# Pair adds on VectorE ahead of the combining matmuls, and a last norm by chunks of 128 tokens

## The chip, the cores and the metric

The kernel runs on one core of a Trainium2 chip. The metric is the device time of one execution in microseconds (us). Before the change three runs took 2816.64, 2818.56 and 2826.01 us; the median is 2818.56.

## The reference

Two transformer blocks follow one another over 512 tokens of width 1024, all in float32. The first is a two-layer hybrid of gated delta rule, latent attention and a linear recurrence. The second is one layer of attention and retention, and then a mixture of 64 experts, of which every token is sent to 8. Only the end of the second block is touched by the change:

```
x   = x + g2[:, None] * ffn_x          # ffn_x: shared expert + the sum of 8 weighted expert rows of each token
out = rmsnorm_2(x, final_norm_g)       # x * rsqrt(mean(x*x) + 1e-6) * gain, over the 1024 channels of a token
```

For each token the eight expert rows, already weighted, are summed, scaled channel by channel with the gate `g2`, and added to the residual. Then each token is divided by its root mean square and multiplied by a gain for each channel.

## The kernel before

Activations are kept transposed. `xT` holds the residual as 128 partitions x 8 blocks of channels (`k`, `KD` = 8) x 512 tokens, and tokens are taken in four chunks of 128 (`c`, `CH` = 4). The function `experts` (line 1853) does the routing, the loop over blocks of expert rows, and the tail. In the loop each block's result is scattered to a table in DRAM, `rows`, which has eight rows of 1024 for each token.

The tail begins when the last scatter has landed. Every engine has its own program, in an order written out by hand, and they are tied together by semaphores.

SP (line 1992 on) loads the table back. A chunk is 128 tokens x 8 rows x 1024; it goes in two loads of 2 MB, the lower and the upper 512 columns (line 1998). There are three buffers of one chunk each (`yt`, over the weights' memory), so the loads of chunks 0 to 2 are issued one after another, and those of chunk 3 wait until the matmuls of chunk 0 are done (`acc_mm`). Last come four stores of `out`, each of two blocks of channels for all 512 tokens, once VectorE has written them (`fin_v`, line 2003).

PE (line 2141 on) sums and transposes in one step. For each block of 128 channels it multiplies the eight row blocks of 128 x 128 with the identity and accumulates them in one PSUM region, so that the eight rows of a token are added and turned at once (line 2150). That is 8 x 8 matmuls for a chunk, 256 in all; the profile has two records for each f32 matmul. The first four blocks of channels wait for the chunk's first load, the other four for its second. Two pairs of PSUM banks alternate between chunks. Behind all chunks PE takes the column sums of the squares (line 2155), and, when VectorE has the reciprocals, spreads them over the partitions with four products (`norm_rows`, line 1262, called from line 2158).

VectorE multiplies each block with the gate and adds it to `xT`, four blocks behind four blocks of matmuls (line 2485). ScalarE squares a chunk when all eight blocks of it are added (line 2239), and VectorE sums the squares over the blocks (`sum_squares`, line 2478), one chunk behind. After the last chunk there is one root on ScalarE (line 2241), one reciprocal (line 2492) and eight scalings of 128 x 512 (line 2495), each a block of channels for all tokens.

## Time and profile before

| what | us |
|---|---|
| median of three runs | 2818.56 |
| lowest and highest run | 2816.64, 2826.01 |
| the profiled execution's own time | 2823.97 |
| its span in the profile | 2822.1 |
| PE busy | 2601.9 (92%) |
| VectorE (DVE) busy | 1284.6 (46%) |
| ScalarE (ACT) busy | 943.2 (33%) |
| GpSimd (POOL) busy | 341.9 (12%) |

The profile comes from one execution. Its span runs from the first to the last instruction that the profiler saw; the execution's own time is a little longer. PE is the matrix engine, PEld its weight loads, DVE is VectorE, ACT is ScalarE, POOL is GpSimd and SP the engine that issues most of the transfers. "L2150" is line 2150 of the kernel. A row of a timeline or of the chain gives the start and the duration in us from the span's start. The granted clock (PEclk) is the share of full speed that PE was given: 1.00 is 2.4 GHz, 0.50 is 1.2 GHz.

### The profile page before, as it was taken

Reading aid. Unit: us, or ns where it says so; the run is one execution under the profiler, and the core shown is the slowest. Engines: PE = TensorE matmul, PEld = TensorE weight load, DVE = VectorE, ACT = ScalarE, POOL = GpSimd, SP = SyncE. Lnnn points to the kernel's source line nnn. Section 1 sums busy time; section 2 is a strip of 40 time slices with the busy share of each in tenths; the row PEclk is TensorE's granted clock in tenths of the full one; section 3 lists DMA queues with packets and bytes.
Section 4 is the critical chain, followed back from the end, with each engine's and each line's share of the span. In section 5 each row is a group of like instructions: output and inputs, shape, how many; then the busy total and the mean of one; then the engine's idle time right before and its main releaser. Section 6 shows DMA issues by size and latency. Waiting matters only on the chain. (4 is left out here: it accounts for less than half of the span.)

```text
span 2822.1 us, 30139 instructions
## 1 busy us (share of the span) xinstructions
PE 2601.9 (92%) x10110; PEld 1629.7 (58%) x10110; DVE 1284.6 (46%) x2141; ACT 943.2 (33%) x1515; POOL 341.9 (12%) x352
## 2 busy tenths in 40 slices
PE   6798999999679999999969998996899999999978
PEld 3456754458445675444745444354566667676657
DVE  4564212453365431045342227423766666666633
ACT  3201223323220112233230205101166666666630
POOL 0000000220000000021000000000133333333420
PEclk9799999999789999999979998896999999999989
DMA  3240112102133101120221210012589999999955
GB/s 140 110 152 31 38 45 75 60 16 75 70 112 134 60 31 52 60 75 1 90 99 52 67 45 0 0 38 83 215 319 356 360 353 346 359 359 354 367 196 194
DMA packets 83092, 394.23 MB, mean 140 GB/s; under 512 B 18480, under 2 KB 18608, under 8 KB 64688
## 3 DMA queue, kind: packets, MB, share of 16 engines
q1 hardware_dynamic: 63120, 359.29, 34.2%
q0 software_dynamic: 19872, 33.60, 3.1%
q8 instruction: 63, 1.03, 0.1%
q14 instruction: 37, 0.30, 0.0%
HBM read 391.77 MB, written 39.85 MB: 153 GB/s over the span
## 5 line engine op out<-in xcount | busy, mean ns | idle before, releaser
L397 PE MATMUL bank<-hT,ring 128*128 128x512 f32 x1216 | 550.8, 610 | 7.4 <-DMA ring<-in_stream 5.2
L397 PEld LDWEIGHTS bank<-hT,ring 128*128 128x128 f32 x1216 | 234.7, 197 | 288.7 <-issue 286.6
L2424 DVE TENSOR_TENSOR weights_low<-expert_weights,weights_high 128x1024 fp32r<-128x1024 f32 x272 | 327.6, 1225 | 159.2 <-ACT weights_high L2176 158.9
L2176 ACT ACTIVATE weights_high<-expert_weights 128x1024 fp32r<-128x1024 f32 x272 | 288.1, 1060 | 125.8 <-PE ps L2087 104.1
L2108 PE MATMUL ps<-expert_weights,gT 128*128 128x512 f32 x544 | 246.1, 595 | 1.5 <-ACT gT L2192 1.5
L2085 PE MATMUL ps<-weights_high,xb_parts 128*128 128x512 f32 x544 | 243.2, 447 | 3.1 <-DVE xb_parts L2430 3.1
L2086 PE MATMUL ps<-weights_low,xb_parts 128*128 128x512 f32 x544 | 216.2, 397 | 0.0
L2087 PE MATMUL ps<-weights_high,xb_parts 128*128 128x512 f32 x544 | 216.2, 397 | 0.0
L2254 POOL COPY toki<-tok_all 128x1 int32 (+1 forms) x70 | 82.0, 1172 | 677.3 <-DVE tok_all L2419 672.2
L2108 PEld LDWEIGHTS ps<-expert_weights,gT 128*128 128x128 f32 x544 | 98.1, 190 | 100.2 <-issue 98.4
L1448 PE MATMUL ps<-hT,ring 128*128 128x512 f32 (+1 forms) x352 | 133.2, 536 | 0.0
L2085 PEld LDWEIGHTS ps<-weights_high,xb_parts 128*128 128x128 f32 x544 | 103.0, 189 | 41.2 <-DVE weights_low L2424 15.5
L2086 PEld LDWEIGHTS ps<-weights_low,xb_parts 128*128 128x128 f32 x544 | 103.0, 189 | 37.6 <-issue 15.8
L2087 PEld LDWEIGHTS ps<-weights_high,xb_parts 128*128 128x128 f32 x544 | 102.8, 189 | 25.2
L2270 POOL DMA_INDIRECT expert_rows<-y,sdst x68 | 70.1, 1031 | 384.8 <-ACT y L2199 367.3
L1186 POOL TENSOR_TENSOR sm<-sm,CST 128x4 f32<-128x4 f32 x8 | 8.1, 1014 | 887.0 <-DVE sm L1048 887.0
L2199 ACT ACTIVATE y<-ps 128x512 f32<-128x512 f32 x136 | 81.3, 598 | 90.0 <-PE ps L2108 87.9
L2257 POOL DMA_INDIRECT xb<-h2rows,toki x70 | 98.4, 1406 | 59.6 <-POOL toki L2254 57.1
L1448 PEld LDWEIGHTS ps<-hT,ring 128*128 128x128 f32 x352 | 67.1, 191 | 66.0 <-issue 62.4
L657 PE MATMUL bank<-mixed_low,wsplit 128*128 128x512 f32 x256 | 101.3, 396 | 0.0
L2430 DVE TENSOR_TENSOR xb_parts<-ps,xb_parts 128x512 fp32r<-128x512 f32 x136 | 87.6, 686 | 16.4 <-ACT xb_parts L2181 14.7
L1158 DVE TENSOR_TENSOR wsplit<-ring,wsplit 128x1024 fp32r<-128x1024 f32 x32 | 39.8, 1250 | 108.4 <-ACT wsplit L864 108.4
(464 smaller groups left out, 3981.9 us busy)
## 6 DMA issues: line engine op xcount, KB each, us to landing
expert_weights<-in_expert_up SPq DMA_DIRECT2D x68, 2048.0 KB, 11.6
ring<-in_stream SPq DMA_DIRECT2D x160, 512.0 KB, 3.5
expert_weights<-in_expert_down SPq DMA_DIRECT2D x68, 1024.0 KB, 7.0
lat<-in_ada SPq DMA_DIRECT2D x48, 512.0 KB, 3.8
expert_weights<-expert_rows SPq DMA_DIRECT2D x8, 2048.0 KB, 20.0
expert_weights<-in_stream SPq DMA_DIRECT2D x6, 512.0 KB, 6.8
arena<-in_const SPq DMA_DIRECT2D x1, 2432.0 KB, 14.1
xT<-in_x SPq DMA_DIRECT2D x2, 1024.0 KB, 6.1
```

The source lines that it names most:

```text
L397: last = mm(b[:], w[:, k * P:(k + 1) * P], hT[:, k, :], start=(k == 0), stop=(k == KD - 1))
L657: mm(bank[o % 2][:], wh[:, c], ml, start=False, stop=False)
L1448: last = mm(bank[u % 2][:, 0:n], w[:, k * P:(k + 1) * P], hT[:, k, a:a + n], start=(k == 0), stop=(k == KD - 1))
L2085: mm(bank[3 + b], xhl[:, 0, k, :], hup[:, cols], start=(k == 0), stop=False)
L2086: mm(bank[3 + b], xhl[:, 0, k, :], lup[:, u % UN, cols], start=False, stop=False)
L2087: last = mm(bank[3 + b], xhl[:, 1, k, :], hup[:, cols], start=False, stop=(k == KD - 1))
L2108: last = mm(bank[6 + half], gT[:, b, k, :], wdn[:, u % UN, k * D + half * 512:k * D + half * 512 + 512], start=(k == 0), stop=(k == 1))
L2176: af(hup[:, cols], wup[:, u % UN, cols], ACT.Copy).then_inc(s["hup_a"], 1)
L2254: nc.gpsimd.tensor_copy(toki[:, b:b + 1], column(tok_all, i, u)).then_inc(s["tok_p"], 1)
L2257: nc.gpsimd.indirect_dma_start(out=xb[:, b, :], out_offset=None, in_=h2rows, in_offset=bass.IndirectOffsetOnAxis(ap=toki[:, b:b + 1], axis=0),
L2424: v.tensor_tensor(lup[:, u % UN, cols], wup[:, u % UN, cols], hup[:, cols], ALU.subtract).then_inc(s["lup_v"], 1)
L2430: v.tensor_tensor(xhl[:, 1, ks, :], bank4[1 + half], xhl[:, 0, ks, :], ALU.subtract).then_inc(s["xt_v"], 1)
```

## The change

PE adds only four blocks instead of eight. Ahead of that, VectorE adds rows 4 to 7 of each token to rows 0 to 3, in place, one operation of 128 x 2048 for each load, as soon as the load has landed (`pairs`); PE waits for it (`pair_v`) instead of the load.

The last norm is taken chunk by chunk: column sum, root, reciprocal, row product, scaling and store each go over 128 tokens instead of 512. The row product of a chunk goes to a bank of its own (`ROW_BANK`). A store now holds all eight blocks of channels of one chunk, in runs of 128 elements where there were runs of 512. The order of PE, ScalarE and VectorE is written out by hand again.

```diff
+        ROW_BANK = (3, 4, 0, 3)
...
-                for k in range(0, KD, 2):
-                    sp.wait_ge(s["fin_v"], k + 2)
-                    sp.dma_start(out.rearrange("p (k n) -> p k n", k=KD)[:, k:k + 2, :], h2T[:, k:k + 2, :]
-                                 ).then_inc(s["out_done"], 16)
-                sp.wait_ge(s["out_done"], 16 * KD // 2)
+                for c in range(CH):
+                    sp.wait_ge(s["fin_v"], KD * (c + 1))
+                    sp.dma_start(out.rearrange("p (k n) -> p k n", k=KD)[:, :, c * P:(c + 1) * P],
+                                 h2T[:, :, c * P:(c + 1) * P]).then_inc(s["out_done"], 16)
+                sp.wait_ge(s["out_done"], 16 * CH)
...
-                for c in range(CH):
+                def combine(c):
...
-                            pe.wait_ge(rows_in[2 * c + k // (KD // 2)], 16)
-                        for m in range(TOPK):
+                            pe.wait_ge(s["pair_v"], 2 * c + k // (KD // 2) + 1)
+                        for m in range(TOPK // 2):
...
+                def column_sum(c):
                     pe.wait_ge(s["fsum_v"], c + 1)
...
+                def row(c):
+                    pe.wait_ge(s["norm_rec"], c + 1)
+                    if c == 3:
+                        pe.wait_ge(s["fin_v"], KD)
+                    mm(bank[ROW_BANK[c]][:, 0:P], hr[:, c:c + 1].to_broadcast([P, P]), ident, start=True, stop=True
+                       ).then_inc(s["norm_row"], 1)
+
+                combine(0)
+                combine(1)
+                column_sum(0)
+                combine(2)
+                row(0)
+                column_sum(1)
+                combine(3)
+                row(1)
+                column_sum(2)
+                row(2)
+                column_sum(3)
+                row(3)
...
-                act.wait_ge(s["norm_sum"], 1)
-                af(hs[:, 0:CH], bank[7][:, 0:CH], ACT.Sqrt, bias=epsc, scale=1.0 / D).then_inc(s["norm_sqrt"], 1)
+                    act.wait_ge(s["norm_sum"], c + 1)
+                    af(hs[:, c:c + 1], bank[7][:, c:c + 1], ACT.Sqrt, bias=epsc, scale=1.0 / D).then_inc(s["norm_sqrt"], 1)
...
+                def pairs(c, half):
+                    dve.wait_ge(rows_in[2 * c + half], 16)
+                    y8 = yt(c).rearrange("p (m n) -> p m n", m=TOPK)[:, :, half * 512:half * 512 + 512]
+                    step("pair_v", v.tensor_tensor(y8[:, 0:4, :], y8[:, 0:4, :], y8[:, 4:8, :], ALU.add))
...
+                def scaled(c):
+                    dve.wait_ge(s["norm_row"], c + 1)
+                    at = slice(c * P, (c + 1) * P)
+                    for k in range(KD):
+                        step("fin_v", v.scalar_tensor_tensor(h2T[:, k, at], xT[:, k, at], fn[:, k:k + 1], bank[ROW_BANK[c]][:, 0:P],
+                                                             ALU.mult, ALU.mult))
+
+                pairs(0, 0)
+                pairs(0, 1)
+                pairs(1, 0)
+                add_rows(0)
+                pairs(1, 1)
+                sum_squares(0)
+                pairs(2, 0)
+                add_rows(1)
+                recip(0)
+                pairs(2, 1)
+                sum_squares(1)
+                pairs(3, 0)
+                add_rows(2)
+                recip(1)
+                pairs(3, 1)
+                scaled(0)
+                sum_squares(2)
+                scaled(1)
+                recip(2)
+                add_rows(3)
+                sum_squares(3)
+                scaled(2)
+                recip(3)
+                scaled(3)
```

`add_rows(c)` is the loop of eight adds from before, for one chunk, and `recip(c)` waits for the root of chunk `c` and takes the reciprocal of one column.

## Rows read from the trace of the kernel before

**Rows 1.** Chain of waits, in order of time: start, us, engine and line.

```profile
2734.99 9.60 DMA expert_weights<-expert_rows
...
2744.73 60.27 PE ps L2150 x512
...
2805.02 1.12 DVE xT L2485 x4
2806.15 3.60 DVE y L2478 x2
...
2809.79 0.60 PE ps L2155 x2
...
2810.42 0.27 ACT hs L2241
...
2810.71 0.19 DVE hr L2492
...
2810.94 2.09 PE ps L1262 x8
...
2814.47 3.95 DVE hT L2495 x6
```

**Rows 2.** DMA issues of the whole span: operation, count, KB each, median us to landing.

```profile
out<-hT SPq DMA_DIRECT2D x4, 512.0 KB, 3.0
```

**Rows 3.** Timeline of VectorE: start, us, line, count, idle time before.

```profile
2755.00 1.12 DVE L2485 SCALAR_TENSOR_TENSOR xT<-ps,mod,xT 128x128 f32<-128x128 f32 x4 [32.90 <-PE ps L2150]
```

**Rows 4.** Windows: length, busy us of five engines, PEclk, DMA share, GB/s.

```profile
2746.00:2748.00 2.00, 2.00 (x11) 2.00 (x11) 0.00 (x0) 0.00 (x0) 0.00 (x0) 0.50 1.05 394
2752.00:2754.00 2.00, 2.00 (x20) 2.00 (x19) 0.00 (x0) 0.00 (x0) 0.00 (x0) 1.00 1.04 386
2780.00:2782.00 2.00, 2.00 (x20) 2.00 (x20) 0.00 (x0) 0.00 (x0) 0.00 (x0) 1.00 0.71 262
2782.00:2784.00 2.00, 2.00 (x20) 2.00 (x20) 0.42 (x2) 0.00 (x0) 0.00 (x0) 1.00 0.06 25
```

**Rows 5.** Line 1998 in 2766 to 2768: the eighth load alone.

```profile
L1998 SPq DMA_DIRECT2D expert_weights<-expert_rows x1: 5294/5294/5294, 2764.3 to 2764.3; - x1
...
DMA to landing us min/median/max: 19.6/19.6/19.6
```

**Rows 6.** Groups by line and form: count, busy us, mean ns, idle before.

```profile
L2424 DVE TENSOR_TENSOR weights_low<-expert_weights,weights_high 128x1024 fp32r<-128x1024 f32 x272 | 327.6, 1225 | 159.2 <-ACT weights_high L2176 158.9
L2430 DVE TENSOR_TENSOR xb_parts<-ps,xb_parts 128x512 fp32r<-128x512 f32 x136 | 87.6, 686 | 16.4 <-ACT xb_parts L2181 14.7
...
L1113 DVE TENSOR_TENSOR arena<-arena 128x512 f32<-128x512 f32 x8 | 7.6, 956 | 0.3
...
L2478 DVE TENSOR_REDUCE y<-xb 128x128 f32<-128x1024 f32 x4 | 7.6, 1913 | 0.0
L2239 ACT ACTIVATE xb<-xT 128x1024 f32<-128x1024 f32 x4 | 4.2, 1057 | 72.2 <-DVE xT L2485 72.2
```

**Rows 7.** The page's span in 40 equal slices: GB/s that the DMAs moved.

```profile
GB/s 140 110 152 31 38 45 75 60 16 75 70 112 134 60 31 52 60 75 1 90 99 52 67 45 0 0 38 83 215 319 356 360 353 346 359 359 354 367 196 194
```

**Rows 8.** DMA: queue in 2735 to 2785 (packets, MB, share); an issue.

```profile
q1 hardware_dynamic: 8320, 16.78, 92.3%
...
col<-in_cols SPq DMA_DIRECT2D x2, 55.0 KB, 2.0
```

**Rows 9.** Timeline of ScalarE: root, squares, root.

```profile
1451.05 0.30 ACT L1589 ACTIVATE sm<-sm,CST 128x4 f32<-128x4 f32 x1 [2.77 <-DVE sm L1703]
1451.25 1.01 ACT L1594 ACTIVATE tmp<-dv 128x256 f32<-128x256 f32 x3
...
1463.89 0.26 ACT L1596 ACTIVATE sm<-ps,CST 128x2 f32<-128x2 f32 x1 [1.71 <-PE ps L1270]
```

**Rows 10.** Windows of patchy PE work in the second block and the routing.

```profile
1922.00:1936.00 14.00, 9.47 (x32) 6.38 (x32) 7.21 (x12) 6.53 (x10) 0.00 (x0) 0.50 0.16 65
2001.00:2012.00 11.00, 6.47 (x36) 5.54 (x34) 10.69 (x14) 3.90 (x4) 0.00 (x0) 1.00 1.02 430
```

More of the change, by code:

```diff
@@ L2147, in _ @@
                         if k % (KD // 2) == 0:
-                            pe.wait_ge(rows_in[2 * c + k // (KD // 2)], 16)
-                        for m in range(TOPK):
+                            pe.wait_ge(s["pair_v"], 2 * c + k // (KD // 2) + 1)
+                        for m in range(TOPK // 2):
                             last = mm(bank4[1 + 4 * (c % 2) + k // 4][:, k % 4, :], yt(c)[:, m * D + k * P:m * D + (k + 1) * P], ident,
-                                      start=(m == 0), stop=(m == TOPK - 1))
+                                      start=(m == 0), stop=(m == TOPK // 2 - 1))
                         last.then_inc(s["acc_mm"], 1)
-                for c in range(CH):
+                def column_sum(c):
                     pe.wait_ge(s["fsum_v"], c + 1)
-                    last = mm(bank[7][:, c:c + 1], fsum[:, c * P:(c + 1) * P], one, start=True, stop=True)
-                last.then_inc(s["norm_sum"], 1)
-                pe.wait_ge(s["norm_rec"], 1)
-                norm_rows(pe, nc, s, bank, ident, 0, hr, CH, 3)
+                    mm(bank[7][:, c:c + 1], fsum[:, c * P:(c + 1) * P], one, start=True, stop=True).then_inc(s["norm_sum"], 1)
+                def row(c):
[16 more added lines that the diff above has]
+                row(3)
             @block.scalar
@@ L2479, in sum_squares, with add_rows @@
                                     ).then_inc(s["fsum_v"], 1)
-                for c in range(CH):
+                def pairs(c, half):
+                    dve.wait_ge(rows_in[2 * c + half], 16)
+                    y8 = yt(c).rearrange("p (m n) -> p m n", m=TOPK)[:, :, half * 512:half * 512 + 512]
+                    step("pair_v", v.tensor_tensor(y8[:, 0:4, :], y8[:, 0:4, :], y8[:, 4:8, :], ALU.add))
+                def add_rows(c):
                     for k in range(KD):
@@ L2487, in _, with recip @@
                                                               ALU.add))
-                    if c:
-                        sum_squares(c - 1)
-                sum_squares(CH - 1)
-                dve.wait_ge(s["norm_sqrt"], 1)
-                v.reciprocal(hr[:, 0:CH], hs[:, 0:CH]).then_inc(s["norm_rec"], 1)
-                dve.wait_ge(s["norm_row"], 1)
-                for k in range(KD):
-                    step("fin_v", v.scalar_tensor_tensor(h2T[:, k, :], xT[:, k, :], fn[:, k:k + 1], bank[3], ALU.mult, ALU.mult))
+                def recip(c):
+                    dve.wait_ge(s["norm_sqrt"], c + 1)
+                    v.reciprocal(hr[:, c:c + 1], hs[:, c:c + 1]).then_inc(s["norm_rec"], 1)
+                def scaled(c):
[28 more added lines that the diff above has]
+                scaled(3)
         nc.all_engine_barrier()
```

2 lines of the change are left out of this document (1 added, 1 removed).

## The prediction

> **What bounds the kernel now.** The page was read first, then the chain of waits in order of time, then the tail (everything from 2734.99 us) engine by engine. The page gives PE 92% of the span, but the change touches only the tail, so the share says nothing about it. The chain shows what does [rows 1]: the first load of expert rows is issued at 2734.99 and lands 9.60 us later; then one unbroken piece of PE, the 512 records of the combining matmuls, from 2744.73 to 2805.00; then add, sums, column sum, root, row products and scaling, one after another, to 2818.42. The last store lands 3.0 us after its issue at 2818.4, at 2821.4 [rows 2], and the span ends 0.7 later, at 2822.1. In these 60 us PE is the engine that ends last: VectorE's groups of four adds start every 7.15 us ((2805.02 - 2755.00) / 7) [rows 1, 3], which is 64 records for half a chunk, while the eight loads pass at some 390 GB/s [rows 4], 2.1 MB in 5.4 us. The loads run ahead: the eighth is issued at 2764.29 and lands 19.6 later, at 2783.9 [rows 5], and the traffic dies away there, from 262 GB/s to 25. So 21 us lie between the last landing and the last combining matmul.
>
> **The change part by part.** *Half the matmuls.* Four per block of 128 instead of eight: 32 records for half a chunk, 3.6 us at the clock's upper level [rows 1, 3], 7.15 at the lower, where the granted clock is half [rows 4]. 128 of 256 matmuls go, 28.6 us of PE work, but not all of it is gained: PE is now faster than a load (3.6 against 5.4), so the loads become the bound and the end hangs on the last landing.
>
> *Eight pair adds.* Each adds 128x2048 to 128x2048, both in SBUF, and stands between a landing and its matmuls. The trace has no f32 add of that size. 128x1024 takes 1225 ns and 128x512 686 (the latter partly from PSUM), so 1.05 ns an element, and 1225 + 1024 x 1.05 gives 2.3 us [rows 6]. Bounds: not below 1.2 (the half-size row), and 3.8 if the slowest add of 512 (956 ns) is taken four times. I take 2.3: the 1225 row is the nearest in size, and it ran under loads at 346 to 367 GB/s (the eight slices ahead of the last two [rows 7]). VectorE's work for a chunk: two pair adds 4.6, two groups of adds 2.2 [rows 1], sum of squares 1.9 [rows 6], reciprocal 0.2 [rows 1], together 8.9 against 10.8 for two loads. It keeps up, so pair adds 1 to 7 cost nothing beyond the landings; with 3.8 each a chunk is 11.9 and VectorE is 1 us late in each, 4 to 5 in all. PE starts at 2746.9 with the clock down, and has 1.8 us of slack in each half to make that up before the eighth.
>
> Is VectorE free at the last landing? Loads land about 5.4 apart, the seventh near 2778.5. The pair add of 3's first half ends at 2780.8; the adds of chunk 2 (whose matmuls end near 2779.1) at 2783.0; the reciprocal of chunk 1 at 2783.2. Yes, with 0.7 to spare.
>
> *From the last landing to the end.* 2783.9; pair add 2.3: 2786.2; sixteen matmuls 3.6: 2789.8. Queued behind them on PE is the row product of chunk 1, 0.5 (eight records took 2.09 [rows 1], two are one product): 2790.3. VectorE meanwhile scales chunk 0 (eight operations on 128x128 from PSUM, 2.2 like the adds) and sums chunk 2 (1.95): 2790.35. Now the order written for VectorE matters: scaling of chunk 1 waits for that row product and stands ahead of chunk 3's adds. Scaling 2.2: 2792.5; reciprocal 0.2: 2792.7; adds of chunk 3 2.2: 2794.9; ScalarE's square 1.1 [rows 6]: 2796.0; sum 1.95: 2798.0; scaling of chunk 2 2.2: 2800.2 (the column sum, 0.6, and the root, 0.3, of chunk 3 lie beside it [rows 1]); reciprocal 0.2: 2800.4; row product 0.55: 2800.9; scaling of chunk 3 2.2: 2803.1; ten hand-overs at 0.03: 2803.4. Store 3.0 + 0.5: 2806.9; end 0.7: 2807.6. From the last combining matmul to the end this is 17.8 us, against 17.1 now (2805.0 to 2822.1): by this sum the chunked norm earns nothing, because two scalings stand on the path in place of the wide ones that it removes. The gain is the matmuls' end, 2805.0 to 2789.8 = 15.2, less 0.7.
>
> *The stores.* Four, as before, 512 KB each, but in runs of 128 elements (512 bytes) where there were runs of 2 KB. The first three are issued at about 2788, 2793 and 2800 and lie under other work. For the last: the 2 KB runs of the loads cost 89 ns each (92.3% of 16 engines' 50 us over 8,320 packets [rows 8]). If a run costs by its size, nothing is added to 3.0; if each costs as much as one of 2 KB, 64 runs an engine take 5.7 instead of 1.4, plus 4.3. The nearest row, 55 KB in runs of 440 bytes, landed in 2.0 [rows 8], under the 3.0 of the 2 KB runs, so I stay near the lower end: plus 0.5. The Trainium skill (DMA: Bandwidth & Descriptors, section Why small descriptors are slow (HBM only)) states a fixed overhead of about 3 cycles for each packet beside its 32-byte beats; by that, as an estimate, four runs of 512 bytes take 76 beats where one of 2 KB takes 67, plus 0.2 us. No row here has runs of exactly 512 bytes.
>
> *Moved or added at nothing.* ScalarE's root of a chunk now stands ahead of the next chunk's square, and its column sum behind the next chunk's matmuls on PE; that square needs the same matmuls, by way of the adds, so nothing is later for it. PE's new wait for a pair add has only matmuls of that same half behind it; VectorE's wait for a landing has the adds and sums of earlier chunks behind it, which are due later by the list above. The fourth chunk's two loads now wait for a matmul group that ends near 2756 instead of 2762; SP is still blocked in the sixth load's issue and the queues are full, so they land when they did. If that cover were gone, at most 6 us would be won. Four roots instead of one: a square between roots needs no new function table; in the second block a root, squares and a root follow each other with no load between them [rows 9]; if each switch cost one load of 1.28 us, the one behind chunk 3's square would still lie beside the sum of squares.
>
> **The rivals.** *The clock falls between the halves.* PE will work 3.6 of each 5.4 us, 66%. The trace has both outcomes for such patchy work: 68% busy over 14 us at the lower level throughout, and 59% over 11 us at the upper [rows 10]. It falls to half here after the 14.5 us wait and is up again by 2752, after 7 us of unbroken work [rows 4]. If it is down for the last half, 7.15 instead of 3.6: 3.6 later, span 2811.2, 2807.7 on the scale of the median. Against its lasting: at the lower level a half takes longer than a load, PE no longer waits, and unbroken work raises it again.
>
> *Lower level for all eight halves.* From 2746.9, 8 x 7.15 = 57.2 end at 2804.1, and 17.8 behind them make 2821.9: no change, 2818.4. The Trainium skill (TensorE: Matmul & The Clock Gate, section Loop structure matters more than you think) warns of just this nest, a wait for a transfer ahead of each batch of matmuls, as the one that lets PE go cold. What the unbroken 2744.73 to 2805.00 shows of the rise speaks against it.
>
> *Runs of 512 bytes cost like 2 KB.* Store 2, issued at 2800.2, then holds the queues to 2807.5, the last one to 2813.2; span 2813.9, gain 8.2, 2810.4. For it only that the trace has no such store.
>
> *VectorE becomes the bound, and the kernel is slower.* All its work in the tail is 8 pair adds and 4 x (2.2 + 1.95 + 0.2 + 2.2) = 26.2 us. With a pair add of p it ends, with 1.7 of waits and 4.5 for store, hand-overs and end, at 2744.6 + 26.2 + 1.7 + 4.5 + 8p = 2777.0 + 8p. It loses from p = 5.6 us on, and is 0.3% slower at 6.7; p = 7 gives 2833.0, 2829.5 on the median's scale. For it: in-place writes at three streams under full loads, which the trace doesn't show at this size. Against: the 1225 ns row ran under loads too.
>
> **How the numbers follow.** The profiled execution took 2823.97 us, 1.87 around its span; the three runs' median is 2818.56, 5.4 lower. The sum's 14.5 off the span gives 2809.5 for that execution and 2818.56 - 14.5 = 2804.1 for the median. Chances: the forecast 0.72; clock down in the last half 0.15; down throughout 0.03; dear runs 0.05; VectorE the bound 0.05. Range: 2800 if the pair add is at its lower bound (1.1 earlier), the last load drains by 2781.5 (2.4 earlier) and the runs cost nothing extra (0.5); 2811 takes in the clock's case and the dear runs. About 0.3%, 8.5 us, is what a measurement of this kernel can tell from no change, so faster means below 2810.1. Faster: nearly all of the forecast's chance and most of the clock's, 0.80; within: what is left of these, the lower level throughout and the dear runs, 0.15; slower 0.05.
>
> **What would show it.** Landings unchanged, the last near 2783.9 of the span; pair adds of about 2.3 us; the last combining matmul near 2790 and VectorE's adds of chunk 3 starting about 3 us later, behind a scaling; 17 to 18 us from there to the end. Wrong would be: pair adds over 3.8, PE busy without a gap at the lower level, landings moved by more than 2 us, a last store over 4.5 us, or function table loads between squares and roots.

## The result: 2800.37 us, 15 us from the tail and some more from ahead of it

Five runs of the changed kernel took 2797.54 to 2803.33 us, median 2800.37; the kernel before took 2816.15 to 2826.01, median 2818.56, in the five runs beside them. The ratio is 0.9931, 95% interval [0.9914, 0.9948], which puts it at 2799.1 us on the scale of the median before: 5.0 us under the forecast of 2804.1 and just under the low end of the range. When both kernels were run again side by side, the ratio was 0.9916 [0.9892, 0.9941]. One run of a later kernel, `padded`, took 6748.94 us, more than twice as long as its eleven others, and is left out of the tables below.

The profiled execution took 2800.66 us, its span 2798.8, against 2822.1 before. The page of the changed kernel:

```profile
span 2798.8 us, 29666 instructions
...
PE 2564.8 (92%) x9854; PEld 1597.1 (57%) x9854; DVE 1306.0 (47%) x2176; ACT 944.5 (34%) x1518; POOL 341.9 (12%) x352
```

256 records of PE are gone and 21.4 us of VectorE's work have come. The list of the changed kernel's DMA issues (count, KB each, median us to landing) answers [rows 2]: a store lands 3.5 us after its issue instead of 3.0.

```profile
out<-hT SPq DMA_DIRECT2D x4, 512.0 KB, 3.5
```

The chain that ends last, in order of time (start, us, what), answers [rows 1]:

```profile
2726.68 0.64 SPq L1999
...
2756.07 19.61 DMA expert_weights<-expert_rows
...
2775.71 2.30 DVE expert_weights L2503
...
2778.05 3.84 PE ps L2151 x32
2781.89 0.24 PE ps L2163 x2
...
2782.15 2.16 DVE hT L2521 x8
2784.31 0.07 DVE hr L2515
2784.38 2.07 DVE xT L2509 x8
...
2786.47 1.06 ACT xb L2258
...
2787.56 1.87 DVE y L2497
2789.43 2.06 DVE hT L2521 x8
...
2791.62 0.81 PE ps L2163 x2
...
2792.45 0.35 DVE hT L2521
```

To compare it with [rows 1], count from the first load's issue, which is at 2726.68 here and at 2734.99 there. Call that stretch, from the first load's issue to the end of the span, the tail: 2822.1 - 2734.99 = 87.1 us before, 2798.8 - 2726.68 = 72.1 after. The unbroken 60 us of PE are gone from the chain. In their place stands a landing at 49.0, followed by one pair add, one half of matmuls and VectorE's queue. So the tail gave 15.0 us. The other 8.3 us between the two profiles lie in work that the change doesn't touch: the first load is issued that much earlier. Both parts are followed below.

PE's timeline (start, us, count, idle before) shows the halves of 32 records, and VectorE's group by form the pair add, a term that [rows 6] could only bound:

```profile
2738.82 9.17 PE L2151 MATMUL ps<-CST,expert_weights 128*128 128x128 f32 x64 [16.92 <-DVE expert_weights L2503]
2749.57 3.84 PE L2151 MATMUL ps<-CST,expert_weights 128*128 128x128 f32 x32 [1.58 <-DVE expert_weights L2503]
2756.53 5.23 PE L2151 MATMUL ps<-CST,expert_weights 128*128 128x128 f32 x32 [3.12 <-DVE expert_weights L2503]
...
2778.05 3.84 PE L2151 MATMUL ps<-CST,expert_weights 128*128 128x128 f32 x32 [1.35 <-DVE expert_weights L2503]
```

```profile
L2503 DVE TENSOR_TENSOR expert_weights<-expert_weights 128x2048 f32<-128x2048 f32 x8 | 18.3, 2292 | 35.9 <-DMA expert_weights<-expert_rows 35.9
```

PE now waits before every half but the second, and VectorE waits 35.9 us for landings. The windows of the changed kernel (PEclk, DMA share and GB/s are the last three columns) answer [rows 4]: the traffic dies away at the last landing, as it did; the clock is down when PE begins, and once more in the fourth half.

```profile
2738.00:2740.00 2.00, 1.18 (x5) 1.21 (x6) 0.67 (x1) 0.00 (x0) 0.00 (x0) 0.50 1.05 387
...
2756.50:2761.70 5.20, 5.17 (x34) 5.17 (x34) 3.88 (x2) 0.00 (x0) 0.00 (x0) 0.71 1.05 388
...
2773.00:2775.00 2.00, 2.00 (x19) 2.00 (x20) 1.89 (x9) 0.15 (x1) 0.00 (x0) 1.00 0.21 78
2775.00:2777.00 2.00, 1.71 (x16) 1.51 (x14) 1.29 (x1) 0.91 (x1) 0.00 (x0) 1.00 0.01 2
```

### The profile page after: what moved, and what is told of

It reads as the page before. It is cut to its first block and busy times, and to the rows that moved or that the text cites. A ratio compares the mean times of both kernels' runs of the same rounds, so it can differ in the third digit from the quotient of the medians.

```text
span 2798.8 us, 29666 instructions
## 1 busy us (share of the span) xinstructions
PE 2564.8 (92%) x9854; PEld 1597.1 (57%) x9854; DVE 1306.0 (47%) x2176; ACT 944.5 (34%) x1518; POOL 341.9 (12%) x352
## 5 line engine op out<-in xcount | busy, mean ns | idle before, releaser
L2087 PEld LDWEIGHTS ps<-weights_low,xb_parts 128*128 128x128 f32 x544 | 102.9, 189 | 37.6 <-issue 15.8
L2449 DVE TENSOR_TENSOR xb_parts<-ps,xb_parts 128x512 fp32r<-128x512 f32 x136 | 87.7, 687 | 16.2 <-ACT xb_parts L2200 14.5
```

The costliest lines, as they stand in the source:

```text
L2087: mm(bank[3 + b], xhl[:, 0, k, :], lup[:, u % UN, cols], start=False, stop=False)
L2449: v.tensor_tensor(xhl[:, 1, ks, :], bank4[1 + half], xhl[:, 0, ks, :], ALU.subtract).then_inc(s["xt_v"], 1)
```

## Experiments on the tail

The theory: the pair adds gave all of the tail's 15.0 us, because the last landing took PE's place as what sets the end; the chunked norm gave nothing. The rival: the norm has its share. In each experiment the tail is read from the profile, since a whole time also holds what lies ahead of it.

**The same two kernels again**, and **one half of the change each**. `pairs_only` keeps the wide norm; `chunks_only` keeps eight matmuls to a block.

```diff
 pairs_only, against the changed kernel
-                combine(0)
...
-                row(3)
+                for c in range(CH):
+                    combine(c)
+                for c in range(CH):
+                    pe.wait_ge(s["fsum_v"], c + 1)
...
+                norm_rows(pe, nc, s, bank, ident, 0, hr, CH, 3)
```

```diff
 chunks_only, against the changed kernel
-                            pe.wait_ge(s["pair_v"], 2 * c + k // (KD // 2) + 1)
-                        for m in range(TOPK // 2):
+                            pe.wait_ge(rows_in[2 * c + k // (KD // 2)], 16)
+                        for m in range(TOPK):
...
-                pairs(0, 0)
...
-                pairs(3, 1)
```

> The changed kernel once more, nothing edited. Two numbers are read: the tail, from the issue of the first load of expert rows to the end of the span (87.1 us before, 72.1 after the change), and what lies ahead of it (2735.0 and 2726.7 in the two profiled executions). Theory: the change moves the tail alone, by 15.0, and what lies ahead differs from execution to execution with the moments at which PE's clock is granted. Then the tail is 72.1 within 0.3, the stretch ahead comes out anywhere from 2726 to 2735, and the ratio of the times is nearer to 0.9947 (15.0 of 2818.6) than to 0.9931, say 0.9935 to 0.996. Rival: the smaller program also runs faster ahead of the tail, by 3 to 5 us, and the stretch ahead is again near 2727 with a ratio of 0.993.

> The kernel before against itself, nothing edited. Theory: tail 87.1 within 0.3, the stretch ahead between 2726 and 2735, the ratio 1.000 within 0.0018, which is the size of what a comparison of equal kernels leaves. Rival (the stretch ahead belongs to the program): again 2735 within 1 us.

> The pair adds and half the matmuls alone; norm, scaling and stores as before the change, over all 512 tokens at the end. Theory (the chunked norm earns nothing): from the last combining matmul, 55.2 us into the tail as in the changed kernel, follow adds 1.1, square 1.1, sum 1.9, column sums 0.6, root 0.3, reciprocal 0.2, row products 2.1, eight wide scalings 5.4, store 3.0, end 0.7: tail 71.6, the same as the changed kernel's 72.1 within 1 us; ratio to before 0.9945. Rival (the chunks carry part of the gain): the tail is 75 or more.

> The norm, scaling and store by chunks alone; PE adds eight blocks as before, waiting for the loads themselves. Theory: PE is the bound, its last combining matmul comes 70.0 us into the tail as before, and behind it the same steps as in the changed kernel take 16.9: tail 86.9, no change, ratio 1.000 within 0.002. Rival (the chunks carry part of the gain): the tail is 84 or less.

| kernel | median us | ratio to before | tail |
|---|---|---|---|
| changed, again | 2799.04 | 0.9916 [0.9892, 0.9941] | 72.05 |
| before, again | 2820.52 | 0.9993 [0.9976, 1.001] | 87.2 |
| pairs only | 2801.86 | 0.9927 [0.9901, 0.9953] | 71.3 |
| chunks only | 2821.45 | 1.0 [0.9984, 1.0016] | 87.6 |

The two kernels run again repeat their tails to 0.1 us. The pair adds alone give 15.8 us of the tail, the chunked norm alone costs 0.5. For the whole time the theory of `a_again` missed: the ratio is 0.9916 where it had 0.9935 to 0.996, and the first load is again issued early, at 2726.25, as its rival had it. The rival of `b_again`, 2735 again, missed too: 2726.51. PE's timeline of the kernel with pair adds alone, and then that of the kernel with chunks alone:

```profile
2779.42 3.84 PE L2151 MATMUL ps<-CST,expert_weights 128*128 128x128 f32 x32 [1.35 <-DVE expert_weights L2499]
2783.09 0.73 PE L2170 MATMUL ps<-CST,y 128*128 128x1 f32 x6
2787.47 0.38 PE L2170 MATMUL ps<-CST,y 128*128 128x1 f32 x2 [3.65 <-DVE y L2493]
```

```profile
2788.19 14.54 PE L2151 MATMUL ps<-CST,expert_weights 128*128 128x128 f32 x128
```

With pairs alone, PE waits for each half as in the changed kernel. With chunks alone it runs 128 records without a gap, as it did before.

**Where the tail's end is bound.** Three kernels take one suspect each. `no_add` has no pair adds and the loads whole, so the sum of rows 4 to 7 is left out; `half_loads` leaves out the loading of these rows too; `double_seven` gives VectorE a second add of the same size ahead of the first seven.

```diff
 no_add, against the changed kernel
-                            pe.wait_ge(s["pair_v"], 2 * c + k // (KD // 2) + 1)
+                            pe.wait_ge(rows_in[2 * c + k // (KD // 2)], 16)
-                pairs(0, 0)
...
-                pairs(3, 1)
 half_loads, besides
-                        sp.dma_start(yt(c).rearrange("p (k n) -> p k n", k=TOPK)[:, :, cols],
+                        sp.dma_start(yt(c).rearrange("p (k n) -> p k n", k=TOPK)[:, 0:TOPK // 2, cols],
...
-                                     rows[c * P * TOPK:(c + 1) * P * TOPK, cols].rearrange("(p k) n -> p k n", k=TOPK)
+                                     rows[c * P * TOPK:(c + 1) * P * TOPK, cols].rearrange("(p k) n -> p k n", k=TOPK)[:, 0:TOPK // 2, :]
 double_seven
+                    if (c, half) != (3, 1):
...
+                        step("twice_v", v.tensor_tensor(xb[:, 2:4, :].rearrange("p a (m n) -> p (a m) n", n=512), y8[:, 0:4, :], y8[:, 4:8, :],
+                                                        ALU.add))
```

> The changed kernel without the pair adds: TensorE combines only rows 0 to 3 of each token's eight, straight after the load (the sum of rows 4 to 7 is left out); the loads are as large as before. Theory (the loads' landings set the end, VectorE adds only its own 2.3 us behind the last): last landing 49.0 us after the first issue as before, last combining matmul at 49.0 + 3.84 = 52.9 instead of 55.2, the stretch from the first issue to the end 72.1 - 2.3 = 69.8 us, or down to 67.6 if the scaling of chunk 1, which now finds VectorE free, leaves the way too. Rival (VectorE's reading and writing of the landed rows slows the loads): the last landing comes some us earlier than 49.0 and the stretch is under 67 us.

> As the kernel without the pair adds, and rows 4 to 7 are not loaded either (their sum is left out), so the eight loads move 8 MB in place of 16 MB. Theory (in the changed kernel the loads pace the combining, TensorE's 3.84 us for a half of a chunk stand against 5.4 us from landing to landing): now TensorE is the pace: first landing at about 7 us, eight halves of 3.84 us and some 1.8 us for a lower clock in the first: the last combining matmul ends at 39 to 40 us after the first issue, the stretch to the end is 54 to 57 us. Rival (the loads' time goes by something else than their size, so that the landings stay at 49.0): 67 to 70 us.

> The changed kernel with a second pair add of the same size, into a scratch tile that nothing reads, ahead of each of the first seven pair adds. What it tells: how much room VectorE has, which decided between the forecast and its rival with VectorE as the bound. From the first landing (9.7 us after the first issue) to the last (49.0) there are 39.3 us; VectorE's work in them becomes 7 times 4.6 for the pair adds, 3 times 2.15 for the adds of rows, 2 times 1.9 for the sums and 0.4: 42.9 us. Theory (VectorE becomes the bound when its own work exceeds the landings' pace): it is late by 3.6 us or more at the last landing, a stretch from the first issue to the end of 75.5 to 78 us. Rival (the waits between the loads take it all): 72.1 to 73 us.

`no_add`: tail 2800.0 - 2730.03 = 70.0. The last half starts 49.2 us after the first load's issue, straight at its landing, and ends at 53.0 (PE's timeline):

```profile
2779.22 3.84 PE L2151 MATMUL ps<-CST,expert_weights 128*128 128x128 f32 x32 [1.41 <-DMA expert_weights<-expert_rows]
```

So a landing doesn't move when VectorE leaves the rows alone, and the pair adds cost only the last one's 2.2 us. `half_loads`: tail 2773.6 - 2719.83 = 53.8, just under the theory's 54 to 57. PE's timeline has no wait for a landing left in it after the first:

```profile
2725.63 16.03 PE L2151 MATMUL ps<-CST,expert_weights 128*128 128x128 f32 x128 [10.58 <-DMA expert_weights<-expert_rows]
...
2741.64 7.39 PE L2151 MATMUL ps<-CST,expert_weights 128*128 128x128 f32 x64
...
2749.24 7.39 PE L2151 MATMUL ps<-CST,expert_weights 128*128 128x128 f32 x64
```

The loads are what sets the pace in the changed kernel, and PE would be next. `double_seven`: tail 2798.1 - 2722.05 = 76.05, in the theory's 75.5 to 78. VectorE's timeline has no wait left near the end, and the eighth pair add starts at 53.0 instead of 49.0:

```profile
2768.48 2.28 DVE L2506 TENSOR_TENSOR xb<-expert_weights 128x2048 f32<-128x2048 f32 x1
2770.68 2.28 DVE L2508 TENSOR_TENSOR expert_weights<-expert_weights 128x2048 f32<-128x2048 f32 x1
2772.88 2.15 DVE L2514 SCALAR_TENSOR_TENSOR xT<-ps,mod,xT 128x128 f32<-128x128 f32 x8
2774.95 0.15 DVE L2520 RECIPROCAL hr<-hs 128x1 f32<-128x1 f32 x1
2775.02 2.27 DVE L2508 TENSOR_TENSOR expert_weights<-expert_weights 128x2048 f32<-128x2048 f32 x1
```

With pair adds at twice their cost, VectorE is 4.0 us late: the rival of VectorE as the bound was real as a mechanism, and still far from turning the gain into a loss. The whole time of this run, 2800.02 us, shows none of that, because its first load happened to be issued 4.6 us earlier than in the changed kernel's profile.

**Getting more out of the tail.** `order` takes the scaling of chunk 1 out of the way of chunk 3's adds; `quarters` is `pairs_only` with the last load, its pair add and the wait of its matmuls cut in two; `order_quarters` is both.

```diff
 order, against the changed kernel: PE
-                row(1)
                 column_sum(2)
+                row(1)
                 row(2)
 VectorE
                 pairs(3, 1)
-                scaled(0)
                 sum_squares(2)
-                scaled(1)
-                recip(2)
+                scaled(0)
                 add_rows(3)
+                recip(2)
+                scaled(1, range(0, 3))
                 sum_squares(3)
+                scaled(1, range(3, KD))
+                recip(3)
                 scaled(2)
-                recip(3)
                 scaled(3)
```

```diff
 quarters, against pairs_only
-                    for half in range(2):
+                    for half in range(2 if c < 3 else 3):
                         cols = slice(half * (D // 2), (half + 1) * (D // 2))
+                        if c == 3 and half:
+                            cols = slice(512 + (half - 1) * 256, 512 + half * 256)
...
+                        elif c == 3 and k == 6:
+                            pe.wait_ge(s["pair_v"], 2 * CH + 1)
```

> The changed kernel with VectorE's and TensorE's last steps in another order: the scaling of chunk 1 is split in 3 and 5 blocks around the sum of chunk 3's squares, the adds of chunk 3 no longer wait behind the scaling of chunk 1, and the column sum of chunk 2 is ahead of the row of chunk 1. Theory (behind the last matmul VectorE is the queue: 16.9 us, of which 2.16 are the scaling of chunk 1 that runs ahead of the adds of chunk 3 only because of the order): 1.4 to 2.0 us less, a stretch from the first load's issue to the end of 70.1 to 70.7 us instead of 72.1. Rival (the waits for TensorE's and ScalarE's small steps fill the room): 72 to 72.5. Time: about 2797.5 by the theory, 2799 to 2800 by the rival.

> Pair adds with the wide last norm, and the last of the eight loads cut into two of 256 columns, each with its own pair add and two output blocks of matmuls. Theory (the last load's landing and what is queued behind it set the end): in the changed kernel the last landing is 49.0 us after the first load's issue, then 2.3 for the pair add and 3.8 for the matmuls. In quarters the first half of that add and of the matmuls lies ahead of the last landing, so 1.15 and 1.9 go: the last combining matmul ends at 55.2 - 3.1 = 52.1 us after the first issue instead of 55.2, and the stretch from the first issue to the end is 71.3 - 3.1 = 68.2 us instead of the 71.3 of the kernel with pair adds and the wide norm. Rival (the smaller transfers cost as much as they give, 1024-byte runs instead of 2048): 70 to 71.3. The time is about 2797.5 if the stretch ahead of the first load is as in the other kernels with pair adds (2726 to 2728), 2802 if it is as in the kernel before (2731).

> The kernel with the better order of VectorE's and TensorE's last steps (69.8 us from the first load to the end) together with the last load cut into two of 256 columns (which moved the last combining matmul from 55.0 to 53.4 us after the first load, where TensorE's two last halves, 7.7 us behind the seventh pair add, are the limit). Theory (the two gains add, since one lies ahead of the last matmul and the other behind it): 53.4 + 14.8 = 68.2 us from the first load to the end, a time of 2796 to 2797 with 2726.5 to 2727 ahead of it. Rival (VectorE's smaller last steps come to lie in one another's way): 69.5 to 70 us.

| kernel | median us | ratio to before | tail | last matmul's end after the first load |
|---|---|---|---|---|
| order | 2796.04 | 0.9915 [0.9892, 0.9937] | 69.8 | 55.0 |
| quarters | 2800.85 | 0.9918 [0.9896, 0.9941] | 70.0 | 53.4 |
| order and quarters | 2799.65 | 0.9917 [0.9903, 0.9931] | 69.0 | 53.3 |

`order` gave 2.3 us, a little more than expected. VectorE's timeline:

```profile
2775.82 2.15 DVE L2521 SCALAR_TENSOR_TENSOR hT<-xT,fn,ps 128x128 f32<-128x128 f32 x8
2777.88 2.15 DVE L2509 SCALAR_TENSOR_TENSOR xT<-ps,mod,xT 128x128 f32<-128x128 f32 x8
...
2781.16 1.87 DVE L2497 TENSOR_REDUCE y<-xb 128x128 f32<-128x1024 f32 x1 [0.29 <-ACT xb L2258]
2782.94 1.37 DVE L2521 SCALAR_TENSOR_TENSOR hT<-xT,fn,ps 128x128 f32<-128x128 f32 x5
...
2784.31 4.20 DVE L2521 SCALAR_TENSOR_TENSOR hT<-xT,fn,ps 128x128 f32<-128x128 f32 x16
```

Chunk 3's adds start at 2777.88 as its matmuls end (2777.94), and the gap that they leave while ScalarE squares is filled with scaling, all but 0.29 us. `quarters` gave 1.3 of the 3.1 expected. Its PE timeline says why:

```profile
2782.31 7.38 PE L2155 MATMUL ps<-CST,expert_weights 128*128 128x128 f32 x64 [1.69 <-DVE expert_weights L2504]
```

The last 64 records run without a gap: once the eighth landing is cut, PE's two last halves, 7.4 us behind the seventh pair add, are the limit, and the cut of the eighth can save no more. With both edits the last matmul ends as early, at 53.3, but the adds of chunk 3 then wait 1.0 us for the scaling of chunk 0: 69.0 instead of 68.2. All three have shorter tails than the changed kernel. Their medians don't rank them, as the next part shows.

## Experiments on what lies ahead of the tail

The profiles differ by 8.3 us ahead of the first load, and so do two executions of one kernel. Here is the first load's issue by SP's timeline in the kernel before, in its second profile (`b_again`) and in its third (`b_look`):

```profile
2734.99 23.92 SPq L1998 DMA_DIRECT2D expert_weights<-expert_rows  x6
```

```profile
2726.51 34.48 SPq L1998 DMA_DIRECT2D expert_weights<-expert_rows  x8
```

```profile
2731.48 29.13 SPq L1998 DMA_DIRECT2D expert_weights<-expert_rows  x7
```

Same program, and up to 8.5 us apart. Laid beside the first profile, VectorE's timeline of the second runs 0.2 us ahead at 315, 1.5 at 542, 4.6 at 800, 7.1 at 1063, 5.9 at 1510, 10.4 at 1833, and 8.5 from 2028 on. That of the changed kernel runs 0.7, 2.2, 3.8, 5.0, 5.7, 10.3 and 8.3 ahead at the same places. It goes in jumps. One of them lies between the first record of L1490 and the first of L1553, 432 records of PE in both profiles. The windows of that stretch, in the first profile and in the second (PEclk is third from the end):

```profile
1691.09:1853.32 162.23, 147.25 (x432) 68.00 (x432) 85.95 (x161) 50.70 (x106) 0.00 (x0) 0.85 0.00 0
```

```profile
1685.19:1844.19 159.00, 143.05 (x432) 67.36 (x432) 85.86 (x161) 50.85 (x106) 0.00 (x0) 0.87 0.00 0
```

The first needs 3.2 us more for the same work, at a lower granted clock. One and the same matmul in it falls to the lower level in the first profile and to the upper in the second (PE's timelines):

```profile
1696.03 1.22 PE L1490 MATMUL ps<-dk,dq 64*128 64x512 f32 x1
```

```profile
1690.13 0.69 PE L1490 MATMUL ps<-dk,dq 64*128 64x512 f32 x1
```

One execution therefore says nothing, but many do. The tail repeats to 0.1 us in the kernels profiled more than once, so each run's span less its kernel's tail is taken as what lies ahead. At first this was 2732 on average for the kernel before and 2726 for the changed one, a difference that the spread within a kernel (4.7 us, one standard deviation, for the kernel before) doesn't explain. The theories: A, the size of TensorE's program (`padded`: 128 small matmuls more, as many as the change removes; `big_end`: 512 more, at the end). C, how TensorE was busy at the end of the execution before (`end_dense`, `dense_long`, `dense_1024`: 64, 256 and 1024 matmuls of 512 columns at the end; `b_idle_end`, `b_rest`: the kernel before with a rest of TensorE at its end). D, the tail after all, in some executions (`b_look`). E, the amount of TensorE's work. B, none of these.

```diff
 padded: in combine(0), and ahead of each wait for a pair add
+                        for _ in range(KD * TOPK):
+                            mm(bank[0][:, 0:1], ident, one, start=True, stop=True)
...
+                            for _ in range(KD):
+                                mm(bank[0][:, 0:1], ident, one, start=True, stop=True)
 big_end: behind row(3)
+                for _ in range(512):
+                    mm(bank[7][:, 0:1], ident, one, start=True, stop=True)
 end_dense (64), dense_long (256), dense_1024 (1024): behind row(3)
+                for _ in range(64):
+                    mm(bank[7], ident, xT[:, 0, :], start=True, stop=True)
 b_idle_end, against the kernel before: behind VectorE's last scaling
+                for i in range(2 * D):
+                    v.tensor_copy(xb[:, 2 + i // D, i % D:i % D + 1], fn[:, 0:1])
 b_rest, at the same place
+                for i in range(400):
...
+                    step("rest_v", v.tensor_tensor(xb[:, 2:4, :].rearrange("p a (m n) -> p (a m) n", n=512), y8[:, 0:4, 0:512], y8[:, 4:8, 0:512],
+                                                   ALU.add))
```

> The changed kernel with 128 matmuls of one column each put into TensorE's waits: 64 ahead of the first chunk and 8 ahead of each of the eight waits for a pair add, so that TensorE's program has again as many matmuls as the kernel before. Their results go to a bank that nothing reads then. They lie in waits of 12 us and of 1.35 to 3.12 us, so the stretch from the first load to the end should be 72 to 73 us. What it tells: the stretch ahead of the first load is 5 us shorter on average in the three kernels with half the matmuls (2726.5 in 17 runs) than in the three with all of them (2731.6 in 47). Theory A (the size of TensorE's program sets it): it goes back to 2731 to 2732, a time of 2805 to 2806. Theory B (something else of the change, or chance): it stays at 2726 to 2727, a time of 2800 to 2801.

> The changed kernel with 64 matmuls of 128x512 behind the last row product, so that TensorE ends the execution with some 57 us (64 by 0.89, from the row of such matmuls: 16 records in 7.13 us) of uninterrupted work; nothing reads their result. The stretch from the first load to the end becomes 65.7 + 57 + 0.7 = 123 us, some 3 more if the clock is at its lower level when they begin. What it tells: Theory C (what lies ahead of the first load depends on how busy TensorE was at the end of the execution before): it goes to 2731 to 2732, a time of 2856 to 2860. Theory A (size of TensorE's program; it has 128 records more than the changed kernel, half of what is missing against the kernel before): 2729, a time of 2854. Theory B (neither): it stays at 2726.5, a time of 2851 to 2855. The stretch behind the first load is read from the profile and taken off, so the three are told apart by what is left of the median.

> The changed kernel with 512 matmuls of one column behind the last row product, 1024 records more in TensorE's program, nothing reads their result. At 0.115 us each (16 in 1.84 us in the kernel with 128 of them) they take 118 us, so the stretch from the first load to the end becomes about 65.7 + 118 + 0.7 = 184 us; it is read from the profile and taken off the median, and what is left is the stretch ahead of the first load: 2726.7 on average in the kernels with half the matmuls, 2731 to 2732 in those with all of them (256 records more). Theory A, in proportion to the size of TensorE's program: 2726.7 + 4 times 5 = 2745 to 2748. Theory A', by size but not in proportion (a step somewhere between the two sizes): 2731 to 2733. Theory B (the size doesn't matter): 2725 to 2728.5.

> The kernel before, with 2048 copies of one column behind VectorE's last step, so that TensorE rests for some 120 to 300 us at the end of each execution (their time is read from the profile and taken off; nothing reads what they write). What it tells: the stretch ahead of the first load has been 2731.6 us on average in the kernels with all 512 combining matmuls and about 2727 in those with half of them, and the size of TensorE's program made no difference. Theory C (what lies ahead of the first load depends on how TensorE was busy at the end of the execution before): it comes down to 2726 to 2728. Otherwise: it stays at 2731 to 2732.5.

> The changed kernel with 256 matmuls of 128x512 behind the last row product, four times as many as in the kernel with 64 of them (57.8 us), so some 231 us of uninterrupted TensorE at the end of each execution, and a stretch from the first load to the end of 65.9 + 231 + 0.7 = 298 us, read from the profile and taken off. Theory C: the stretch ahead of the first load goes to 2731 or more, as in the kernels with all the combining matmuls. Otherwise: 2725 to 2728.5, as in the changed kernel.

> The kernel before, unchanged, for another profile. Theory D (the 5 us don't lie ahead of the first load at all: the kernel before sometimes takes longer behind it, which three profiles of 87.1 to 87.6 us happened not to show): over 90 us from the first load to the end in some executions. Otherwise: 87.0 to 87.6 us again, and the first load anywhere between 2720 and 2744.

> The changed kernel with 1024 matmuls of 128x512 behind the last row product, so some 885 us of uninterrupted TensorE at the end of each execution (221.2 us for 256 of them), and a stretch from the first load to the end of 65.7 + 885 + 0.7 = 951 us, read from the profile and taken off. So far the stretch ahead of the first load was 2727 us on average in the kernels with half the combining matmuls, 2729.6 with 58 us of such work behind them, 2735.4 with 221 us (five runs, 2726 to 2741). Theory E (the more TensorE works in an execution, the longer is the stretch ahead of the first load in the next): 2740 or more. Otherwise (2735.4 was a chance): 2725 to 2732.

> The kernel before with 400 adds of 128x2048 into a scratch tile behind VectorE's last step, 400 times 2.3 = 920 us in which TensorE rests (read from the profile and taken off; nothing reads the result). With 124 us of rest the stretch ahead of the first load stayed at 2732.8 us. Theory E, if the rest counts (TensorE's work as a share of the execution falls by a quarter): 2725 to 2729. Otherwise: 2731 to 2733.5.

| kernel | runs | median us | tail | mean ahead of the tail, standard error |
|---|---|---|---|---|
| before, all its runs beside the others, b_again and b_look | 82 | | 87.1 | 2732.0 ± 0.5 |
| chunks only | 12 | 2821.45 | 87.6 | 2732.2 ± 1.1 |
| b_idle_end | 5 | 2941.83 | 207.8 | 2732.8 ± 2.2 |
| b_rest | 6 | 3750.29 | 1014.1 | 2734.7 ± 2.1 |
| changed, both times | 11 | 2800.37, 2799.04 | 72.1 | 2725.6 ± 0.6 |
| pairs only | 6 | 2801.86 | 71.3 | 2728.3 ± 1.6 |
| order | 6 | 2796.04 | 69.8 | 2725.6 ± 1.3 |
| quarters | 6 | 2800.85 | 70.0 | 2728.5 ± 2.0 |
| order_quarters | 5 | 2799.65 | 69.0 | 2729.1 ± 2.0 |
| padded | 11 | 2816.18 | 83.0 | 2730.1 ± 0.9 |
| end_dense | 6 | 2854.45 | 123.5 | 2729.7 ± 1.5 |
| big_end | 5 | 3013.56 | 284.6 | 2726.5 ± 1.4 |
| dense_long | 5 | 3024.29 | 285.9 | 2735.4 ± 2.6 |
| dense_1024 | 6 | 3678.93 | 947.7 | 2728.9 ± 2.6 |

`padded` missed its tail, 83.0 instead of 72 to 73: its 64 first small matmuls took 24.0 us, so that the first half began 22.3 us after the first load's issue instead of 12.1. Each group of eight took 1.84 more, so that the halves came 5.4 us apart, no faster than the landings, and PE never caught up. `big_end` missed its own too, 284.6 instead of 184: its small matmuls took 218.45 us where 118 were expected (the last section shows why). For theory A `padded` came out between the two, and `end_dense` too; `big_end`, with four times as many records, is at 2726.5 where A needs 2731 to 2748. A falls. D has nothing for it in `b_look`: 2818.6 - 2731.48 = 87.1 again, the third profile of the kernel before with that tail and the fourth with `chunks_only`. C falls from one side with `b_idle_end` and `b_rest`, which rest and stay above 2732. `dense_long` spoke for it and for E at 2735.4; `dense_1024`, the fourfold dose, at 2728.9 where E needs 2740 speaks against both. The chip isn't it either: the experiments ran on four of them, and the kernel before, run beside each group, has 2731.2 to 2732.8 on average.

What goes with the difference is the granted clock. The theory of `a_again` had named it: that executions differ by the moments at which PE's clock is granted. Of the 82 runs of the kernel before, the 27 with a mean granted clock of 0.943 or less have 2735.8 us ahead of the tail on average, the 25 with 0.946 or more have 2727.7. Added up from the 20 traces, PE's clock stands at its lower level for 264 to 302 us ahead of the first load, and the stretch is 0.42 us longer for each of these us (correlation 0.91; the scatter left over is 1.9 us, one standard deviation). The two kernels differ in it as well: 285 us before and 275 in the changed kernel, averages of all runs, estimated from each run's clock less the tail's share. At 0.42, or at the 0.34 that the runs of the kernel before give alone, these 10 us make 3.4 to 4.2 of the 6.4 us between 2732.0 and 2725.6. That is read from runs and traces; no experiment set the clock.

What stays open is the rest, and why one program's clock stands longer at the lower level than another's in work that is the same. The kernels with half the matmuls lie between 2725 and 2735, on average over all their 70 runs (with those of `no_add`, `half_loads` and `double_seven`) at 2728.4 ± 0.6, and those with all the matmuls between 2732 and 2735. The four differences tested don't order the kernels.

## Why the prediction was right in the tail and missed the median

**The end moves from PE's work to the last landing: right.** Landing at 49.0 us after the first issue, where the prediction has 2783.9 - 2734.99 = 48.9. `half_loads` and `no_add` show both sides of it. In the span's own time, as the prediction's signs were written, the last landing came at 2775.7 instead of 2783.9 and the last combining matmul ended at 2781.9 instead of 2790; that is its own sign of being wrong (landings moved by more than 2 us), and it comes from ahead of the first load, as shown below.

**Pair adds of 2.3 us, seven of them hidden: right.** 2292 ns, and PE's last half starts 0.04 us behind the eighth. VectorE had 0.82 us to spare ahead of it (0.7 expected), and `double_seven` shows what happens without that.

**Matmuls of 3.6: 3.84.** A term mis-sized by 0.24.

**17.8 us behind the last matmul: 16.9.** 2798.8 - 2781.89. The steps came in the order that the prediction lists, with the scaling of chunk 1 ahead of chunk 3's adds. The row product delayed VectorE by 0.26 instead of 0.55, and the steps from there to the end of the last scaling took 12.5 instead of 13.05, because the next instruction starts some 0.08 before the one ahead of it ends (in VectorE's timeline a reciprocal runs from 2784.22 to 2784.38, and the adds behind it start at 2784.30). The prediction added whole durations. With `chunks_only` at +0.5 and `pairs_only` 0.8 below the changed kernel, "the chunked norm earns nothing" holds. ScalarE loads its function table once in the tail, for 1.28 us at 2752.69 behind the first square, and not again between the later roots and squares, as expected.

**A store of 3.0 + 0.5: right.** From the end of the last scaling, 2794.61, to the end of the span are 4.2 us, 0.5 more than before, and the page has 3.5 against [rows 2]. The 0.5 was a choice between 0 and 4.3 by the nearest row, so that it came out to the tenth is luck. The Trainium skill (DMA: Bandwidth & Descriptors, section Why small descriptors are slow (HBM only)) has a fixed overhead for each packet beside its beats. By it the runs of 512 bytes cost 0.2 more, as an estimate; the trace has 0.5, so the direction agrees and the size is larger.

**The clock.** It fell, but in the fourth half (5.23 us), not in the last, and PE had made it up by the next. The rule of the Trainium skill (TensorE: Matmul & The Clock Gate, section Loop structure matters more than you think) that a long wait for a transfer in front of every matmul makes them run cold agrees with two halves here, the first, behind a wait of 16.92, and the fourth, behind 3.12; behind waits of 1.35 to 1.58 the halves ran at 3.84.

Summed up, the tail gave 15.0 us where the working had 14.5; the 0.9 too many behind the last matmul outweigh the 0.24 and the 0.1 too few ahead of it. **The step that failed is the last one**: "The sum's 14.5 off the span gives ... 2818.56 - 14.5 = 2804.1 for the median". It takes for granted that everything ahead of the first load stays where it was, and the range of 2800 to 2811 allows only for the tail's own unknowns. The kernel before has 2732.0 us there on average, the changed one 2725.6: 6.4 us that no step had. The miss is 3.7 by the medians and 5.0 by the ratio. It is smaller than 6.4 because the median of 2818.56 stands for 2729.6 ahead of the tail (2818.56 - 1.87 - 87.1), less than the average; the changed kernel's median run has 2726.4, and these 3.2 with the tail's 0.5 are the 3.7. Chance within a kernel doesn't make the 6.4 (errors of 0.5 and 0.6). By the estimate above, 3.4 to 4.2 of it go with less time at the clock's lower level in work that the change doesn't touch; why the program has less of it is not settled, nor is the rest. What could have been seen ahead of the result is its size: the three runs of the kernel before, 9.4 us apart, in a program whose tail is the same each time.

## What to carry to other kernels

Measure a change to a kernel's end from a mark just ahead of it in each profile: here that stretch repeated to 0.1 us where whole times of one kernel scattered by more than 20. Compare the granted clock ahead of the mark, too. When a bound moves from an engine to a transfer, sum what stands behind the last landing, and look there first for the next gain: reordering VectorE's short steps gave 2.3 us, cutting the last load 1.3. Give a forecast of the whole time the spread of what lies outside the change as well as that of the change.

## What the runs showed of the hardware

The clock can stay at its lower level under unbroken work; the prediction's "unbroken work raises it again" holds for the combining matmuls here and not for these. PE's 1024 one-column records of `big_end` follow each other without a gap for 218.45 us. Ahead of them PE waited 4.56 and 1.55 us, and they begin at the lower level. The windows of that kernel (PEclk third from the end):

```profile
2800.00:2810.00 10.00, 10.00 (x48) 10.00 (x49) 0.00 (x0) 0.00 (x0) 0.00 (x0) 0.50 0.00 0
2810.00:2900.00 90.00, 90.00 (x423) 90.00 (x424) 0.00 (x0) 0.00 (x0) 0.00 (x0) 0.50 0.00 1
2900.00:3010.00 110.00, 110.00 (x517) 110.00 (x517) 0.00 (x0) 0.00 (x0) 0.00 (x0) 0.50 0.00 1
```

At the same place in `end_dense`, behind the same two waits, the 512-column matmuls begin at the lower level and have the upper one from 2800 on:

```profile
2794.00:2797.00 3.00, 3.00 (x5) 1.54 (x6) 2.15 (x8) 0.00 (x0) 0.00 (x0) 0.50 0.56 175
2797.00:2800.00 3.00, 3.00 (x5) 1.32 (x4) 0.00 (x0) 0.00 (x0) 0.00 (x0) 0.52 0.56 174
2800.00:2852.00 52.00, 52.00 (x122) 22.81 (x120) 0.00 (x0) 0.00 (x0) 0.00 (x0) 1.00 0.00 0
```

And the fourth half ran partly at the lower level in all but one of the kernels in which PE waits for pair adds ahead of it: 5.23 us here behind a wait of 3.12, and 5.28 to 6.78 in `a_again`, `order`, `quarters`, `order_quarters`, `pairs_only`, `double_seven`, `end_dense`, `big_end` and `dense_1024` behind 2.34 to 3.11, against 3.81 to 3.84 for the halves behind it. In `dense_long` the fourth half waited less and stayed at the upper level:

```profile
2762.08 3.84 PE L2151 MATMUL ps<-CST,expert_weights 128*128 128x128 f32 x32 [1.74 <-DVE expert_weights L2505]
```

The length of the wait alone doesn't decide it: the sixth half of `double_seven` waited 2.63 us and took 3.84.
